# Last stage of an encoder layer: a round of four expert tiles, its eight gathered rows and its two quads regrouped

**Trace summary.** The page is one execution under the profiler, slowest core; times in us unless marked ns, Lnnn a source line. Parts: engine busy times, 40 slices in busy tenths (PEclk is TensorE's granted clock), DMA queues, the critical chain, the costliest instruction groups (busy, mean ns, idle before and its releaser), DMA issues. The chain is left out here.

```text
span 2048.5 us, 32066 instructions
## 1 busy us (share of the span) xinstructions
PE 1870.9 (91%) x11464; PEld 1500.8 (73%) x11464; DVE 1123.2 (55%) x2243; ACT 776.2 (38%) x1268; POOL 934.7 (46%) x729
## 2 busy tenths in 40 slices
PE   7979779997999996889998799999999999999996
PEld 5867535545999896888997587777777777777774
DVE  3653775323849999995444354444444444444444
ACT  5334222323343333444443243343333343334333
POOL 3474422002667885000005455656566655665562
PEclk9999855598999997999999899999999999999998
DMA  4311240002545454466778788888889988988885
GB/s 167 103 52 42 32 180 0 0 0 91 178 148 170 152 160 132 172 231 240 228 230 271 253 312 298 293 311 306 306 305 327 319 294 292 326 318 300 309 301 192
DMA packets 166004, 427.22 MB, mean 209 GB/s; under 512 B 23456, under 2 KB 74400, under 8 KB 165280
## 3 DMA queue, kind: packets, MB, share of 16 engines
q1 hardware_dynamic: 118992, 273.20, 40.1%
q0 software_dynamic: 45056, 134.38, 18.4%
q10 hardware_dynamic: 1872, 18.56, 2.3%
HBM read 390.02 MB, written 36.04 MB: 208 GB/s over the span
## 5 line engine op out<-in xcount | busy, mean ns | idle before, releaser
L1726 POOL DMA_INDIRECT rows<-in_peer_v,row_i x256 | 269.0, 1051 | 304.9 <-PE psum L1922 229.8
L1717 POOL DMA_INDIRECT spot<-acts_first,spot_i x256 | 284.5, 1111 | 82.5 <-issue 77.4
L1895 PE MATMUL psum<-h2hi,u_hi 128*128 128x256 f32 x1024 | 297.5, 291 | 15.7 <-DVE u_lo L1788 8.7
L1895 PE MATMUL psum<-h2hi,u_lo 128*128 128x256 f32 x1024 | 293.2, 286 | 13.7 <-issue 13.6
L1895 PE MATMUL psum<-h2lo,u_hi 128*128 128x256 f32 x1024 | 293.2, 286 | 7.5 <-issue 7.0
L1895 PEld LDWEIGHTS psum<-h2hi,u_hi 128*128 128x128 f32 x1024 | 197.1, 192 | 73.4 <-issue 53.0
L1905 PE MATMUL psum<-v_hi,w_hi 128*128 128x512 f32 x512 | 205.7, 402 | 5.5 <-issue 5.1
L1905 PE MATMUL psum<-v_hi,w_lo 128*128 128x512 f32 x512 | 205.0, 400 | 2.3 <-issue 2.3
L1905 PE MATMUL psum<-v_lo,w_hi 128*128 128x512 f32 x512 | 204.6, 400 | 1.9 <-issue 1.8
L1895 PEld LDWEIGHTS psum<-h2hi,u_lo 128*128 128x128 f32 x1024 | 195.6, 191 | 14.5 <-issue 14.5
L1793 DVE TENSOR_TENSOR v_lo<-v_raw,v_hi 128x1024 fp32r<-128x1024 f32 x128 | 156.6, 1224 | 88.2 <-ACT v_hi L1746 67.5
(11 more groups left out here) (242 smaller groups left out, 4073.7 us busy)
## 6 DMA issues: line engine op xcount, KB each, us to landing
u_raw<-in_peer_u SPq DMA_DIRECT2D x256, 512.0 KB, 3.8
v_raw<-in_peer_v SPq DMA_DIRECT2D x128, 512.0 KB
acts_first<-gel SPq DMA_DIRECT2D x128, 128.0 KB, 1.9
gates<-chunk ACTq DMA_DIRECT2D x4, 4096.0 KB, 12.1
g_in<-gates SPq DMA_DIRECT2D x64, 256.0 KB
wring<-in_w_in SPq DMA_DIRECT2D x24, 512.0 KB, 3.5
wq_raw<-in_w_query SPq DMA_DIRECT2D x16, 512.0 KB, 5.6
w_out<-in_w_out SPq DMA_DIRECT2D x1, 4096.0 KB, 18.7
```

Of the source, the lines that this page charges most:

```text
L1717: pool.indirect_dma_start(spot[:, t:t + 1], None, spots, bass.IndirectOffsetOnAxis(ap=spot_i[:, t:t + 1], axis=0)).then_inc(s_spot, 16)
L1726: pool.indirect_dma_start(rows[:, slot, :], None, values, bass.IndirectOffsetOnAxis(ap=row_i[:, t:t + 1], axis=0)).then_inc(s_rows[slot], 16)
L1895: last = pe.matmul(psum[:, ACTS + s % 2, 0:DENSE], a[:, s % 2, k, :], b[:, k, GATHERED:T], start=(k == 0 and a is u_hi and b is h2hi), sto ...
```

**Starting point.**

| what | before |
|---|---|
| profiled execution, its own time | 2050.28 us |
| its span in the trace | 2048.5 us |
| PE busy over the span | 1870.9 us (91%) |
| DVE, ACT, POOL busy | 55%, 38%, 46% |
| L1895 matmuls (`activations`), three forms of 1024 | 297.5, 293.2 and 293.2 us |
| L1905 matmuls (`outputs`), three forms of 512 | 205.7, 205.0 and 204.6 us |
| L1726 POOL, gather of rows, x256 | 269.0 us, 1051 ns each; idle before them 304.9 us, of it 229.8 us until PE at L1922 |
| L1717 POOL, gather of spots, x256 | 284.5 us, 1111 ns each |
| size of one load of `u`, of `v`, of `g_in` | 512, 512 and 256 KB |

**Reference program.**

```python
def peer_ffn(h, w_query, sub_keys, u, v):
    ...
    eidx = jnp.take_along_axis(cand_i, pos, axis=-1)
    gate = jax.nn.softmax(best_s, axis=-1)
    ...
    def block(args):
        xt, it, gt = args
        ue = u[it]
        ve = v[it]
        a = jax.nn.gelu(jnp.einsum('nd,ned->ne', xt, ue), approximate=False)
        return jnp.einsum('ne,ned->nd', a * gt, ve)
...
x = x + peer_ffn(h2, ...)
return rmsnorm(x, final_norm_g)
```

**Patch.** A round's eight rows are gathered after both quads of the round before are done, all under one semaphore; they are asked for ahead of the next round's spots instead of behind them. On TensorE the four tiles of a round become an inner hardware loop of two tiles run twice, in the two middle loops of the stage, and both quads follow the fourth tile. VectorE prepares both quads' weights together.

```diff
--- before.py
+++ after.py
@@ -1620,7 +1620,7 @@
         s_u = [sem(f"u5_in{i}") for i in range(E)]
         s_v = [sem(f"v_in{i}") for i in range(E)]
         s_g = [sem(f"g_in{i}") for i in range(2)]
-        s_rows = [sem(f"rows_in{i}") for i in range(VG)]
+        s_rows = sem("rows_in")
         s_uhi, s_ulo, s_act, s_gel = sem("u5_hi_r"), sem("u5_lo_r"), sem("act5_pe"), sem("gel5_r")
         s_vhi, s_vlo, s_wgt, s_whi, s_wlo = sem("v_hi_r"), sem("v_lo_r"), sem("wgt_r"), sem("w_hi_r"), sem("w_lo_r")
         s_out, s_quad = sem("out_pe"), sem("quad_pe")
@@ -1718,20 +1718,21 @@
                                                 bass.IndirectOffsetOnAxis(ap=spot_i[:, t:t + 1], axis=0)).then_inc(s_spot, 16)
 
             def gather_rows(r):
+
+                if r:
+                    pool.wait_ge(s_quad, r)
                 for q in range(r * PER, (r + 1) * PER):
                     for j in range(4):
                         t, slot = token(q, j), (q % PER) * 4 + j
-                        if q >= PER:
-                            pool.wait_ge(s_quad, q - PER + 1)
                         pool.indirect_dma_start(rows[:, slot, :], None, values,
-                                                bass.IndirectOffsetOnAxis(ap=row_i[:, t:t + 1], axis=0)).then_inc(s_rows[slot], 16)
+                                                bass.IndirectOffsetOnAxis(ap=row_i[:, t:t + 1], axis=0)).then_inc(s_rows, 16)
 
             pool.wait_ge(s_index, 3)
             gather_spots(0)
             for r in range(ROUNDS):
+                gather_rows(r)
                 if r + 1 < ROUNDS:
                     gather_spots(r + 1)
-                gather_rows(r)
 
         @block.scalar
         def _(act):
@@ -1817,12 +1818,12 @@
                                   spot[:, c].rearrange("p (j q) -> p j q", j=4)[:, :, two],
                                   picked[:, 2, c].rearrange("p (j q) -> p j q", j=4)[:, :, two], ALU.mult).then_inc(s_coef, 1)
 
-            def weights_of(it, z, half):
-                q = (it - 1) * PER + z
-                wait(dve, s_quad, q - PER + 1)
+            def weights_of(it, half):
+                wait(dve, s_quad, it - 1)
                 dve.wait_ge(s_coef, it + 1)
-                at = ((it - 1 - half * CLOSE) * PER + z) * (COLS - 1) + COLS - 1
-                dve.tensor_copy(window[:, z, :, :], coef[:, :, bass.ds(at, COLS)]).then_inc(s_window, 1)
+                for z in range(PER):
+                    at = ((it - 1 - half * CLOSE) * PER + z) * (COLS - 1) + COLS - 1
+                    dve.tensor_copy(window[:, z, :, :], coef[:, :, bass.ds(at, COLS)]).then_inc(s_window, 1)
 
             def body(it, kind):
                 for e in range(E):
@@ -1834,11 +1835,11 @@
                         if e == 0:
                             coefficients(it, half)
                         if e == 1 and kind == "open" and half:
-                            dve.wait_ge(s_quad, QUADS // 2)
+                            dve.wait_ge(s_quad, CLOSE)
                             for h in range(2):
                                 accumulate(0, h, SUMS + h)
-                        if e % 2 == 0:
-                            weights_of(it, e // 2, half)
+                        if e == 2:
+                            weights_of(it, half)
                     if inside(kind, e, 1):
                         n, s, turn = tile_of(it, e, 1)
                         rest_v(n, s)
@@ -1866,12 +1867,11 @@
             dve.wait_ge(s_coef, 1)
             over_rounds(dve, body)
             coefficients(ROUNDS, 1)
-            for z in range(PER):
-                weights_of(ROUNDS, z, 1)
+            weights_of(ROUNDS, 1)
             dve.wait_ge(s_out, NKEYS)
             for m in range(SPOTS):
                 accumulate(2 + m // 2, m % 2, m)
-            dve.wait_ge(s_quad, QUADS)
+            dve.wait_ge(s_quad, ROUNDS)
             for half in range(2):
                 accumulate(1, half, SUMS + half)
             dve.wait_ge(s_fg, 16)
@@ -1896,46 +1896,52 @@
                                          start=(k == 0 and a is u_hi and b is h2hi), stop=(k == KD - 1 and a is u_lo))
                 last.then_inc(s_act, 1)
 
-            def outputs(n, s, kind, e):
+            def outputs(n, s, kind, at):
                 pe.wait_ge(s_wlo, n + 1)
                 pe.wait_ge(s_vlo, n + 1)
                 for m in range(SPOTS):
                     t, c = slice((m // 2) * P, (m // 2 + 1) * P), slice((m % 2) * BANK, (m % 2 + 1) * BANK)
                     for a, b in ((w_hi, v_hi), (w_hi, v_lo), (w_lo, v_hi)):
                         last = pe.matmul(psum[:, m, :], a[:, s % 2, t], b[:, s % 2, c],
-                                         start=(kind == "first" and e == 0 and a is w_hi and b is v_hi),
-                                         stop=(kind == "last" and e == E - 1 and a is w_lo))
+                                         start=(kind == "first" and at == 0 and a is w_hi and b is v_hi),
+                                         stop=(kind == "last" and at == NKEYS - 1 and a is w_lo))
                 last.then_inc(s_out, 1)
 
-            def quad(it, z, kind):
-
-
-                q = (it - 1) * PER + z
-                pe.wait_ge(s_window, q + 1)
-                if kind == "open" and z == 0 and half_of(it, kind):
+            def quads(it, kind):
+
+
+                pe.wait_ge(s_window, it * PER)
+                if kind == "open" and half_of(it, kind):
                     pe.wait_ge(s_acc, 2)
-                for j in range(4):
-                    pe.wait_ge(s_rows[z * 4 + j], it * 16)
-                for half in range(2):
-                    c = slice(half * BANK, (half + 1) * BANK)
-                    for j in range(4):
-                        last = pe.matmul(psum[j * COLS:(j + 1) * COLS, SUMS + half, :], window[:, z, j, :], rows[:, z * 4 + j, c],
-                                         start=(kind == "open" and z == 0), stop=(kind in ("close", "tail") and z == PER - 1))
+                pe.wait_ge(s_rows, it * (16 * VG))
+                for z in range(PER):
+                    for half in range(2):
+                        c = slice(half * BANK, (half + 1) * BANK)
+                        for j in range(4):
+                            last = pe.matmul(psum[j * COLS:(j + 1) * COLS, SUMS + half, :], window[:, z, j, :], rows[:, z * 4 + j, c],
+                                             start=(kind == "open" and z == 0), stop=(kind in ("close", "tail") and z == PER - 1))
                 last.then_inc(s_quad, 1)
 
+            def two_tiles(it, z, kind):
+                for e in range(E // 2):
+                    n = it * E + z * 2 + e
+                    if kind != "last" or n + 1 < NKEYS:
+                        activations(n + 1, e + 1)
+                    outputs(n, e, kind, n)
+
             def body(it, kind):
-                for e in range(E):
-                    if inside(kind, e, 1):
-                        n, s, _ = tile_of(it, e, 1)
-                        activations(n, s)
-                    outputs(it * E + e, e, kind, e)
-                    if kind != "first" and e % 2:
-                        quad(it, e // 2, kind)
+                if kind in ("plain", "late"):
+                    with pe.Fori(0, PER) as z:
+                        two_tiles(it, z, kind)
+                else:
+                    for z in range(PER):
+                        two_tiles(it, z, kind)
+                if kind != "first":
+                    quads(it, kind)
 
             activations(0, 0)
             over_rounds(pe, body)
-            for z in range(PER):
-                quad(ROUNDS, z, "tail")
+            quads(ROUNDS, "tail")
     keep["later"].close()
```

**Effect.** Run time went up by 12.3%.

The changed kernel took 2292.69 us in the median of 10 runs (2286.07 to 2311.8), the kernel before 2051.06 us in 10 runs of its own (2031.83 to 2074.6): a ratio of 1.1231, 95% interval 1.1182 to 1.128. It is slower by 241.6 us. The profiled execution took 2306.93 us.

A forecast was written before the change was run, and what follows sets the result against it. The prediction took TensorE to bound the last stage, busy 96.79 of 100 us beside a DMA at 0.90. Its terms, -25 - 6 + 25 + 4, gave about -2 us; with row waits hiding some stalls, 2048 us, range 2018 to 2100.

The forecast's parts named there:

- GpSimd needs about 16 x 1.1 us plus gaps, under a round: GpSimd's gathers in each round of the last stage: claimed to fit within a round of about 26.7 us, adding no time.
- "Issue" read as instructions that arrive late, and the shorter code as a gain of 25 us: TensorE's last stage: idle "issue" of 27.4 + 9.1 us blamed on late instructions; code about halved gives up to 36, counted 25.
- A wait of about 25 us for rows asked for as one group: TensorE's rounds: eight rows requested when quads end, needed 22.8 us later, come some 0.9 us late, about 25 us over 30 rounds.
- The 350 GB/s taken as the most that the DMA gives: DMA in the last stage: 315 GB/s at share 0.90 means 350 at most, while rows and loads want 364.
- the strongest rival named for a slower end: Row burst shares DMA evenly with loads; each round waits 3 us, about 2110 us; slower by over 2% given 0.18.
- Fewer turns from quad to tile, 6 us: TensorE's rounds: fewer switches from quad to tile save 0.2 us a round (3.07 against 2.87), 6 us in all.
- The end, 4 us more beside 7.7: Kernel's end: the last eight rows, not only four, wait for the last quad, about 4 us beside the present 7.7.

**Why the prediction was wrong.**

The kernel was forecast at 2048 us, within 2% of before; it took 2292.69 us against 2051.06, a ratio of 1.1231 (1.1182 to 1.128).

**The main cause.** GpSimd now issues a round's 16 gathers (8 of rows, 8 of spots) in one dense run, 1.25 us a gather and 20.0 us long, released by one event, the end of both quads. Such a run holds up the other engines. From 8 us after its start ScalarE's next GELU does not begin (12.2 us late in the mean), and VectorE has nothing to do; from 12 us on TensorE gets one to five matmuls through at a time, loses 6.9 us in gaps and more in slow matmuls after them. Most rounds take 37 to 38 us instead of 26.7. With nothing but three memsets put into the run, a break of 1.1 us after every four gathers, the changed kernel fell from 2292.69 to 2020.46 us, 1.1% faster than the kernel before (ratio 0.9886, 0.9844 to 0.9928). With the spots asked for 14.6 us after the quads, so that pauses of 3.0 and 0.9 us stood around them, it took 2031.63 us (ratio 0.977, 0.9681 to 0.9859, to a before of 2089.52 on that chip).

**The step that failed: "GpSimd needs about 16 x 1.1 us plus gaps, under a round".** With this the forecast put GpSimd's part at nothing. The sum was right (20.0 us, under a round), and the conclusion that GpSimd was therefore out of the matter was not. It was asked only whether the gathers fit in a round, not what they do to the other engines while they are issued. Issuing the gathers cost about 10 us in a heavy round: 37.2 to 38.2 us from quads to quads in most of them, against 27.4 in a round in which GpSimd stopped by itself after the ninth gather.

**"Issue" read as instructions that arrive late, and the shorter code as a gain of 25 us.** No such gain came, and the length of the code is not what makes these waits: 205.2 us of "issue" ahead of the tiles' matmuls took the place of 36.5. With the spots left out and all loops as changed, TensorE waited for "issue" not once, and the kernel took 1972.26 us. With the inner loop written out again, so that a round was as long in code as before, the time was the same, 2291.96 us. The row that could have warned was in the trace: most of the "issue" before the change stands at the end of GpSimd's longest runs, 13.9 us into 8 runs of 4 rows and 8 spots (15 us of gaps together) and 22.1 us into 21 runs of 16 (17 us). So it was, by its place, the gathers' doing as well; the kernel before was not run with its gathers spaced out. That a late instruction is the last link of the hold-up is not excluded in principle, but the trace shows next to no loading of instructions in the stage, 14 packets in 1110 us.

**A wait of about 25 us for rows asked for as one group.** It did not come. In the changed kernel the only wait for rows is the last one, 15.5 us, but its rounds are 38 us long and test little. At full pace the waits for rows before the last one were 4.1 us without spots, 2.9 us with the two pauses, and 17.9 us with the three memsets, which make the run of rows longer. The 350 GB/s taken as the most that the DMA gives were a little too careful: without spots it ran at 342 GB/s and a share of 0.95, which makes 360. And the strongest rival named for a slower end, a DMA shared evenly between rows and loads, was the wrong one: with rows of 512 bytes in place of 4096, and the DMA at a share of 0.43 to 0.54, the kernel still took 2248.08 us.

**Fewer turns from quad to tile, 6 us.** Right in kind, and a little more: with the pauses in place an undisturbed round takes 3.07 + 3 x 2.87 + 4 x 2.79 + 3.57 = 26.4 us, against 26.7 before, 0.3 us a round.

**The end, 4 us more beside 7.7.** Right in kind, and about half of what came: the last wait for rows grew from 7.7 to 15.5 us, by 7.8 us.

**Why the kernel before bore runs of 16.** It had 21 runs of 4 rows, 8 spots and 4 rows and lost 0.79 us in each. Neither the order nor the semaphores explain that: with 4 rows, 4 spots, 4 rows, 4 spots in one dense run the kernel took 2309.01 us, and with the rows' own semaphores back 2318.62 us. The runs before took 22.2 us, those of the changed kernel 20.0. The same link shows inside one kernel: with rows of 512 bytes, 24 runs of 16 gathers in 19.7 to 21.0 us lost 3.5 to 7.4 us each, and two of 23.0 and 24.5 us, in the same order and without a pause, lost nothing. (Among the 21 runs before, all of 21.9 to 22.6 us, length does not order the gaps of 0 to 2.1 us.) What stretches a run is, at least in part, VectorE. In the timeline of the kernel before, the gather that begins with VectorE's subtraction takes 1.96 us in place of 0.94:

```profile
1402.98 1.23 DVE L1788 TENSOR_TENSOR u_lo<-u_raw,u_hi 128x1024 fp32r<-128x1024 f32 x1 [0.52 <-ACT u_hi L1741]
```

```profile
1403.07 1.96 POOL L1717 DMA_INDIRECT spot<-acts_first,spot_i  x1 [0.30 <-issue]
```

Counted in the timelines after 1100 us, 32% of the gathers before the change took over 1.05 us, and 12% of those after. The Trainium skill, SBUF — State Buffer, section "SBUF: two separate sides", says that a GpSimd operation that reads SBUF and a VectorE operation with two SBUF inputs lock each other out of a shared pair of ports; the rows above agree, if asking for a gather counts as such an operation: it took 1.96 us against 0.94, and ended 0.82 us after the subtraction did. This would also explain why a hold-up, once begun, lasts. VectorE ran nothing from 1765.34 to 1779.72, and it fell idle 3.9 us before TensorE's first gap, because the GELU that it waited for was late; from then on nothing spaces the gathers out any more. That this feedback closes was read from the traces and not tried by itself. The waits of single rows for single quads and the old order of rows and spots were not put back one by one either; what the runs show is that the density of GpSimd's run decides.

**What stays open.** By which path the issuing of gathers holds up TensorE and ScalarE is not shown, nor whether one of the two holds up the other or both wait for a third thing. In the trace's semaphore events the count that the second tile's matmuls raise goes up at 1779.28 us, 13.5 us after they ended, so the signal may be what was late rather than ScalarE. It is not the bytes moved, not the size of a row, and not the length of TensorE's loop. Nor is shown how much break, and after how many gathers, is enough: tried were 1.1 us after every four, and 3.0 and 0.9 us after every eight. Why GpSimd stops by itself for some 9.5 us in four of the rounds is not shown either.

**What to carry to other kernels.**

When a change regroups waits, look at what one event now releases in a row on GpSimd, and at how densely the gathers follow one another, not only at their sum. Ask of each busy engine not only whether its work fits, but what the others do meanwhile: here ScalarE, which bounds nothing, showed the hold-up first. Pieces of "issue" on TensorE, in which no engine releases it, are to be laid beside GpSimd's timeline before the code is blamed: here 205.2 us of them shrank to 19.6 with 1.1 us of break after every four gathers. A burst that feeds a slack of several microseconds is better spread over it: two pauses made the same regrouping 2.3% faster than before (1.4% to 3.2%) instead of 12% slower.

**What the runs showed of the hardware that was not expected.**

- A dense run of indirect gathers, 0.94 us each and 0.30 us apart, lets TensorE run for 11 to 12 us and then starves it until about 2.5 us after the run's end, whatever is gathered, and ScalarE's next GELU is late from 8.4 us on: rows of 4096 bytes, of 512 bytes, or single elements (2292.69, 2248.08 and 2292.94 us with rows and spots, short rows and spots, and rows only). Eight gathers alone, 10.1 us, left TensorE unharmed and made one GELU 3.0 us late.
- With 4.2 MB of rows asked for in 10 us, the DMA at a share of 0.95 and 342 GB/s, TensorE was busy 100.00 of 100 us. A DMA this full did not slow it.
- Work added to an engine made the kernel faster: with three memsets of 0.98 us a round on GpSimd it took 2020.46 us instead of 2292.69.
- The price of a gap is more than the gap: with TensorE busy for 4.83 of 12 us, the next 5 us ran at a granted clock of 0.53, and `outputs` took 4.56 us for 2.79.
